# Conditioning rows and a short convolution, rearranged on TensorE in an eight-core decoder layer

## The chip, the cores and the metric

The kernel is one program that runs on all 8 NeuronCores of one Trainium2 chip, in two dies of four cores. The time is that of the slowest core, in device microseconds (us). The cores don't exchange data in the program: each reads the whole set of weights from HBM and produces its own 64 tokens.

## What is computed

One decoder layer for one sequence of 512 tokens of width 1024, all in float32. A conditioning vector `c` gives six groups of 1024 numbers (shift, scale and gate, twice); the mixer joins a short gated convolution and a state-space branch; a search over product keys then picks 16 experts for each of 8 heads and token. Cut to what matters here:

```python
c_act = jax.nn.silu(c)
cond = (c_act @ w_cond + b_cond)                # (1, 6 * 1024)
shift1, scale1, gate1, shift2, scale2, gate2 = jnp.split(cond, 6, axis=-1)
u1 = x * (1.0 + scale1) + shift1
proj = u1 @ w_in
sc_b, sc_c, sc_h, z, xbc, dt = jnp.split(proj, IN_SPLITS, axis=-1)
y_sc = sc_b * causal_dwconv(sc_c * sc_h, sc_conv_w)       # window of 3 tokens
y_sc = group_rms_norm(y_sc, sc_norm_w, SC_HEADS)
...                                             # xbc -> conv of 4 -> state-space scan -> y_ssm
mix = jnp.concatenate([y_sc, y_ssm], axis=-1) @ w_out
x = layer_norm(ALPHA * x + (1.0 + gate1) * mix, ln1_g, ln1_b)
u2 = x * (1.0 + scale2) + shift2                # -> queries -> top keys -> gathered experts
```

## The kernel before

Every engine has a hand-written stream of instructions, and semaphores join them; no scheduler changes the order. In the order of time a core does this:

- **Conditioning.** `w_cond` comes as 48 blocks of 128x1024 (512 KB each), eight for each of the six groups. DVE (VectorE) adds block times a column of `c_act` into a row sum (`cond_units`, L589 and L591), and `cond_columns` (L983) turns a group's sum into columns by 8 matmuls against a column of ones. Blocks 0 to 15 are held in ring slots of the big weight buffer and are loaded by SP (L253). The others go through a ring of four (`cond_raw`), loaded by GpSimd from the moment block 15 has been summed. The first 16 blocks are laid out so that blocks 0 to 7 give shift1 and scale1 for the first half of the channels, blocks 8 to 15 for the second half.
- **The big projection for the state-space branch.** TensorE multiplies 12 tiles of weights by the whole window of 512 tokens. Tiles 0 to 5 are done in two halves of the contraction (`half_tiles`, L1003): the halves q = 0, 1, 2 need only the first half of `xT` and the first columns, q = 3, 4, 5 need the second. Call q reads weight unit q // 2. Then come `dt_rows` (L1057) and the tiles 6, 10, 7, 11, 8, 9 (`xbc_tile`, L1013). A tile reuses the PSUM bank of an earlier tile, so it waits for DVE's convolution of that one (L634).
- **Short convolution and state-space products.** `token_pieces` (L1023) multiplies 66 tokens (64 own and two in front, for the window of 3) by 512 channels, four times; `paired_unit` (L1031) and `gate_units` (L1042) do 64 tokens on two column halves of the array at once, for `sc_b` and `z`. The short convolution goes in two halves of 512 channels, each with a product, a transpose, three taps, a norm. Between them stand the transposes of tokens (`x_tokens`, L1130), their products (`prior_cb` L1139, `prior_outputs` L1150) and `own_tokens` (L1159).
- **Output and queries.** `out_unit` (L1248) eight times, the first LayerNorm with the columns for shift2 and scale2 (L983), then `queries` (L1291) and the search for keys on DVE.
- **Experts.** 64 gathers of 1 MB each by GpSimd (L362), six in flight; DVE dots them with the tokens (L945), TensorE sums them (L1333).

The weights `w_all` come in 38 units of 1 MB, in a fixed order, issued by SP (`load_unit`, L234): units 0 to 3 into a buffer of their own, the others into a ring of ten slots, where unit n takes the place of unit n - 10. SP waits for that with the semaphore `piece`, which TensorE raises when a unit has been used: each call of `token_pieces` raises it piece by piece. Units 14 and 15 are an exception: they wait for piece 12, which is the end of the last `xbc_tile`. SP's queue is in order: a unit that has to wait holds all behind it. Units 6 to 17 are those of the short convolution, 18 to 21 of z, 22 to 29 of the output projection, 30 and 31 of the first queries.

## Time and profile before

| | us |
|---|---|
| median of 3 runs | 447.51 |
| all runs | 447.51, 448.4, 445.99 |
| profiled execution, its own time | 449.69 |
| span of its slowest core (core 0) | 448.0 |
| spans of the cores 0 to 7 | 448.0, 430.2, 433.4, 439.4, 437.6, 443.3, 447.3, 441.3 |

The span goes from the first to the last instruction of a core; the time of the execution holds 1.7 us around it. In the 448.0 us of core 0 TensorE is busy for 322.0, DVE for 256.0, GpSimd for 96.1 and ScalarE for 70.8. The DMA engines move 136.76 MB, at a mean of 305 GB/s. A matmul on float32 operands leaves two records in the trace, so the counts of records are twice those of the program's matmuls. In the rows PE is TensorE, POOL is GpSimd, ACT is ScalarE; "SPq" is the queue of SP.

### The profile page before, as it was taken

What the parts mean: (1) busy time and instruction counts of PE and PEld (TensorE: products, weight loads), DVE (VectorE), ACT (ScalarE), POOL (GpSimd) and SP (SyncE); (2) the same over time, 40 slices, a digit from 0 to 9 for tenths busy, and PEclk for the clock granted to TensorE, in tenths of its full rate; (3) what the DMA queues carried; (4) which work ended last, traced back from release to release, by engine and by line L of the source; (5) the groups of instructions that cost most, each with busy time, mean ns of one, the idle gap of its engine ahead of it and who ended that gap; (6) DMA issues with size and microseconds to landing.
All of it is one profiled execution on the core that took longest, in us unless ns stands there. A gap on an engine that the chain in (4) does not pass through costs nothing.

```text
span 448.0 us, 3476 instructions; the slowest of 8 cores (430.2 to 448.0 us)
## 1 busy us (share of the span) xinstructions
PE 322.0 (72%) x1124; PEld 120.6 (27%) x1124; DVE 256.0 (57%) x590; ACT 70.8 (16%) x165; POOL 96.1 (21%) x124
## 2 busy tenths in 40 slices
PE   0089899689999999998825658535493558775762
PEld 0054443265444534336411013000031001110101
DVE  1653413993951536624365885489853776374563
ACT  1000010543330101401220032000130002300001
POOL 6000201010110000000053224334133323253400
PEclk9999999958989999996875569655587665565555
DMA  6999999993499988799999999999979999999960
GB/s 192 332 322 315 308 351 335 337 320 111 141 304 328 354 302 293 246 330 344 356 309 337 339 347 328 331 334 341 370 241 339 331 334 366 315 290 326 403 285 23
DMA packets 24866, 136.76 MB, mean 305 GB/s; under 512 B 4616, under 2 KB 4744, under 8 KB 11408
## 3 DMA queue, kind: packets, MB, share of 16 engines
q0 software_dynamic: 13824, 83.89, 54.9%
q1 hardware_dynamic: 8928, 52.32, 34.6%
q10 hardware_dynamic: 2096, 0.32, 0.4%
q8 instruction: 9, 0.15, 0.1%
q14 instruction: 9, 0.07, 0.0%
HBM read 136.26 MB, written 0.26 MB: 305 GB/s over the span
## 4 chain that ended last, share of the span: by engine, by line
DMA 38%; PE 34%; DVE 12%; issue 6%; SPq 4%; POOL 3%; ACT 1%; POOLq 0%; DVEq 0%
DMA expert_rows<-in_uv,expert_index 20%; DMA cond_raw<-in_w_cond 8%; PE banks L1333 7%; PE banks L1023 7%; PE banks L1013 7%; DMA weights<-in_w_cond 6%; DMA weights<-in_w_all 5%; SPq L253 4%; PE banks L1291 4%; POOL expert_rows L362 3%; DVE cond_sums L591 2%; DVE conv_sums L634 2%; PE banks L1042 2%; PE banks L1031 2%; PE banks L1343 1%
## 5 line engine op out<-in xcount | busy, mean ns | idle before, releaser
L1333 PE MATMUL banks<-expert_rows,act_of_token 128*64 128x512 f32 x256 | 109.0, 962 | 82.0 <-DVE act_of_token L932 82.0
L945 DVE CUSTOM_DVE_ANT_0 expert_rows<-expert_rows,u_twice 128x1024 f32<-128x1024 f32 x64 | 78.3, 1224 | 53.3 <-DMA expert_rows<-in_uv,expert_index 52.9
L362 POOL DMA_INDIRECT expert_rows<-in_uv,expert_index x64 | 71.2, 1112 | 149.2 <-PE banks L1333 113.6
L1333 PEld LDWEIGHTS banks<-expert_rows,act_of_token 128*64 128x64 f32 x256 | 18.4, 187 | 165.5 <-DVE act_of_token L932 155.1
L253 POOL DMA_DIRECT2D cond_raw<-in_w_cond x32 | 17.3, 541 | 177.3 <-DVE cond_sums L591 139.2
L1003 PE MATMUL banks<-xT,early_weights 128*128 128x512 f32 x96 | 46.0, 644 | 2.8 <-DVE xT L624 2.8
L591 DVE SCALAR_TENSOR_TENSOR cond_sums<-cond_raw,c_act,cond_sums 128x1024 f32<-128x1024 f32 x28 | 35.8, 1279 | 12.5 <-DMA cond_raw<-in_w_cond 12.3
L548 ACT ACTIVATE act<-h 128x1 f32<-128x1 f32 x64 | 12.6, 201 | 147.8 <-DVE h L945 147.7
L1023 PE MATMUL banks<-weights,u_own 128*66 128x512 f32 x64 | 29.9, 623 | 0.0
L634 DVE SCALAR_TENSOR_TENSOR conv_sums<-banks,ssm_conv_w,conv_sums 128x511 f32<-128x511 f32 (+3 forms) x36 | 23.9, 670 | 9.5 <-ACT conv_sums L391 8.5
L932 DVE TENSOR_SCALAR act_of_token<-own_token,act,gates 128x64 f32<-128x64 f32 x64 | 20.4, 318 | 13.8 <-ACT act L548 11.1
L1003 PEld LDWEIGHTS banks<-xT,early_weights 128*128 128x128 f32 x96 | 19.7, 207 | 27.7 <-issue 25.1
L591 DVE SCALAR_TENSOR_TENSOR cond_sums<-weights,c_act,cond_sums 128x1024 f32<-128x1024 f32 x14 | 18.0, 1285 | 13.4 <-DMA weights<-in_w_cond 13.3
L983 PE MATMUL banks<-ones,cond_sums 128*128 128x1 f32 x64 | 10.2, 290 | 21.4 <-DVE cond_sums L591 21.4
L1013 PE MATMUL banks<-xT,weights 128*128 128x68 f32 (+1 forms) x64 | 19.6, 472 | 4.4 <-DVE conv_sums L634 4.4
L1291 PE MATMUL banks<-weights,u_T 128*64 128x512 f32 x64 | 20.1, 786 | 1.1 <-DMA weights<-in_w_all 1.1
L1013 PE MATMUL banks<-xT,early_weights 128*128 128x512 f32 x32 | 17.2, 698 | 2.9 <-DVE conv_sums L634 2.9
L983 PEld LDWEIGHTS banks<-ones,cond_sums 128*128 128x128 f32 x64 | 10.1, 248 | 22.7 <-issue 22.7
L1013 PEld LDWEIGHTS banks<-xT,weights 128*128 128x128 f32 x64 | 11.3, 226 | 13.2 <-issue 13.2
L1248 PE MATMUL banks<-weights,y_mix 128*64 128x512 f32 x64 | 14.1, 594 | 0.0
L724 DVE TENSOR_TENSOR x_weighted<-banks,state_weight 128x512 f32<-128x512 f32 (+1 forms) x8 | 5.1, 684 | 15.6 <-PE banks L1130 9.1
L1023 PEld LDWEIGHTS banks<-weights,u_own 128*66 128x66 f32 x64 | 9.0, 144 | 17.7 <-issue 17.6
(222 smaller groups left out, 277.0 us busy)
## 6 DMA issues: line engine op xcount, KB each, us to landing
weights<-in_w_all SPq DMA_DIRECT2D x34, 1024.0 KB, 18.9
cond_raw<-in_w_cond POOLq DMA_DIRECT2D x32, 512.0 KB, 10.5
weights<-in_w_cond SPq DMA_DIRECT2D x16, 512.0 KB, 17.3
early_weights<-in_w_all SPq DMA_DIRECT2D x4, 1024.0 KB, 27.7
xT<-in_xT SPq DMA_DIRECT2D x2, 1024.0 KB, 21.4
keys<-in_keysT SPq DMA_DIRECT2D x1, 1024.0 KB, 12.5
expert_rows<-in_uv,expert_index POOLq DMA_INDIRECT x64, 11.2
gate_rows<-in_b_cond SPq DMA_DIRECT2D x4, 128.0 KB, 25.0
```

Source lines behind the costliest of these rows:

```text
L253: eng.dma_start(cond_unit(i), a["w_cond"][i]).then_inc(cond_signal(i)[0], 16)
L362: pool.indirect_dma_start(uv[:, i % SLOTS, :], None, a["uv"], bass.IndirectOffsetOnAxis(ap=eidx[:, j, k:k + 1], axis=0))\
L591: ins = dve.scalar_tensor_tensor(out=o, in0=w, scalar=cact[:, 1, k:k + 1], in1=o, op0=ALU.mult, op1=ALU.add)
L634: ins = dve.scalar_tensor_tensor(out=o[:, lost:], in0=src, scalar=ssw[:, m, k:k + 1], in1=o[:, lost:], op0=ALU.mult, op1=ALU.add)
L932: dve.tensor_scalar(diag[:, i % 2, :], sel[:, :], acol[:, i:i + 1], gates[:, i // TOPK, i % TOPK:i % TOPK + 1], ALU.mult, ALU.mult)\
L945: dve.tensor_tensor_reduce(u, u, xd[:, :], 1.0, 0.0, ALU.mult, ALU.add, hcol[:, i:i + 1])\
L983: ins = pe.matmul(bank[7][:, c:c + 1], csum[:, g % 3, i * P:(i + 1) * P], ones[:, 0:1], start=True, stop=True)
L1003: ins = pe.matmul(bank[first + i][:, :], piece(q)[:, (4 * i + kk) * P:(4 * i + kk + 1) * P], xT[:, k, :], start=(k == 0), stop=(k == KD - 1))
L1013: ins = pe.matmul(bank[m % HALVED][:, 0:ts.stop - ts.start], piece(m)[:, k * P:(k + 1) * P], xT[:, k, ts], start=(k == 0), stop=(k == KD - 1))
L1023: ins = pe.matmul(o[0:rows, :], uo[:, k, SCR - rows:], piece(q0 + i)[:, kk * 512:(kk + 1) * 512], start=(k == 0), stop=(k == KD - 1))
L1291: ins = pe.matmul(bank[1][half(p), :], u2T[:, 4 * u + kk, :], unit(Q0 // 2 + 2 * j + u)[:, kk * 512:(kk + 1) * 512], start=(i + u == 0), s ...
L1333: ins = pe.matmul(bank[2][half(h), :], diag[:, i % 2, :], uv[:, i % SLOTS, D + h * 512:D + (h + 1) * 512], start=(i == 0), stop=(i == TILE ...
```

## The change

Four things are changed at once.

1. **First conditioning group.** DVE no longer sums the blocks 0 to 7. TensorE streams each block as it lands against a column of `c_act` (`first_rows`), in two column groups of the array, into rows of PSUM; ScalarE copies them (`rows_out`), and four small matmuls turn them into columns (`rows_to_columns`). `cond_used` now counts from block 8, and a new semaphore `direct` counts the first eight.
2. **Order of the first loads.** Weight unit 0 comes as two halves with a semaphore each. The blocks 8 to 15 follow it directly, then the second half of `xT`, then unit 1. Call q = 2 of `half_tiles` is moved behind the second group's columns.
3. **Short convolution at full width.** The 64 own tokens are done by `sc_own` on array halves, both halves of the channels at once, and 32 tokens in front, of which two are needed, by `sc_lead` on array quarters (c and h, two halves each). Product, transpose, taps and norm are then done once, for all 1024 channels. The units come in another order (`LOADED_AS`): those of c and h for the first half of the contraction are 6 to 9, for the second half 10 to 13, b is 14 to 17. `piece` is raised by 8 at the end of each `sc_lead`, and not by `sc_own`.
4. **Norm conditioning groups.** Behind unit 5 of the output projection `norm_rows` turns both sums into four rows by four matmuls on array quarters; ScalarE copies them, and four matmuls take the place of the sixteen of `cond_columns`.

```diff
-SCR = TOK + K_SC - 1
+LEAD = 32
+UO = LEAD + TOK
+SCP = TOK + K_SC - 1
...
+SC_UNITS, Z_UNITS = SC0 // 2, Z0 // 2
+LOADED_AS = tuple(range(SC_UNITS)) \
+    + tuple(SC_UNITS + 6 * h + 2 * r + second for second in range(2) for r in range(2) for h in range(2)) \
+    + tuple(SC_UNITS + 6 * h + 4 + second for second in range(2) for h in range(2)) \
+    + tuple(Z_UNITS + 2 * h + second for second in range(2) for h in range(2)) + tuple(range(OUT0 // 2, PIECES // 2 + 6))
...
+def summed(i):
+    return i - KD
...
-                load_unit(sp, 0)
-                load_cond(sp, KD, 4)
-                load_unit(sp, 1)
-                load_cond(sp, KD + 4, 4)
+                for h, done in enumerate((first_loaded, e_loaded[0])):
+                    sp.dma_start(piece(h), a["w_all"][0][:, h * D:(h + 1) * D]).then_inc(done, 16)
+                load_cond(sp, KD, KD)
                 load_x(1)
-                for n in range(2, UNITS):
+                for n in range(1, UNITS):
...
-                        sp.wait_ge(s["cond_used"], 2 * (slot_of(n) - HELD_FROM) + 2)
+                        held = 2 * (slot_of(n) - HELD_FROM) + 2
+                        sp.wait_ge(*((s["direct"], held) if held <= KD else (s["cond_used"], summed(held))))
...
+                def rows_out(signal, rows, o):
+                    act.wait_ge(*signal)
+                    act.activation(crows[0:rows, :], o[0:rows, :], ACT.Copy).then_inc(s["crow_out"], 1)
+                rows_out((s["direct"], KD), 2 * 32, bank[7])
...
-                    cond_units(KD * h, KD)
+                    if h:
+                        cond_units(KD, KD)
...
+                def first_rows():
+                    pe.wait_ge(s["cact"], 1)
+                    for k in range(KD):
+                        pe.wait_ge(h_loaded[k], 16)
+                        for h in range(2):
+                            ins = pe.matmul(bank[7][32 * h:32 * h + 32, :], cact[:, 1, k:k + 1].to_broadcast([P, 32]),
+                                            cond_unit(k)[:, h * 512:(h + 1) * 512], start=(k == 0), stop=(k == KD - 1))
+                        ins.then_inc(s["direct"], 1)
+                def rows_to_columns(n, rows, columns):
+                    pe.wait_ge(s["crow_out"], n)
+                    for j in range(4):
+                        ins = pe.matmul(columns(bank[7], j), crows[0:rows, j * P:(j + 1) * P], ident[0:rows, 0:rows:32],
                                         start=True, stop=True)
...
+                def norm_rows():
+                    pe.wait_ge(s["cond_used"], summed((SCALE2 + 1) * KD))
+                    for q in range(4):
+                        ins = pe.matmul(bank[1][32 * q:32 * q + 32, :], ones[:, 0:32],
+                                        csum[:, (SHIFT2 + q // 2) % 3, (q % 2) * 512:(q % 2 + 1) * 512],
+                                        start=True, stop=True)
+                    ins.then_inc(s["crow_mm"], 1)
...
-                def token_pieces(q0, o, rows):
-                    for i in range(4):
-                        unit_wait(pe, (q0 + i) // 2)
-                        for kk in range(2):
-                            k = 2 * i + kk
-                            ins = pe.matmul(o[0:rows, :], uo[:, k, SCR - rows:], piece(q0 + i)[:, kk * 512:(kk + 1) * 512],
+                def own(k):
+                    return uo[:, k, LEAD:]
+                def sc_own(second, r, o):
+                    for h in range(2):
+                        unit_wait(pe, SC_UNITS + 4 * second + 2 * r + h)
+                    for kk in range(4):
+                        k = 4 * second + kk
+                        for h in range(2):
+                            ins = pe.matmul(o[half(h), :], own(k),
+                                            unit(SC_UNITS + 4 * second + 2 * r + h)[:, kk * 512:(kk + 1) * 512],
                                             start=(k == 0), stop=(k == KD - 1))
-                        ins.then_inc(s["piece"], 1)
-                def paired_unit(n, o, left, k0):
-                    unit_wait(pe, n)
+                    ins.then_inc(s["sc_own"], 1)
+                def sc_lead(second):
                     for kk in range(4):
-                        ins = pe.matmul(o[half(kk % 2), :], left[:, k0 + kk, :], unit(n)[:, kk * 512:(kk + 1) * 512],
-                                        start=(k0 + kk < 2), stop=(k0 + kk >= KD - 2))
-                    return ins
-                def gate_units(i, done):
+                        k = 4 * second + kk
+                        for q in range(4):
+                            ins = pe.matmul(bank[6][32 * q:32 * q + 32, :], uo[:, k, 0:LEAD],
+                                            unit(SC_UNITS + 4 * second + q)[:, kk * 512:(kk + 1) * 512],
+                                            start=(k == 0), stop=(k == KD - 1))
+                    ins.then_inc(s["piece"], 8)
+                def paired_units(n, o, second):
                     for h in range(2):
-                        unit_wait(pe, Z0 // 2 + 2 * h + i)
+                        unit_wait(pe, n + 2 * second + h)
                     for kk in range(4):
-                        k = 4 * i + kk
+                        k = 4 * second + kk
                         for h in range(2):
-                            ins = pe.matmul(bank[6][half(h), :], uo[:, k, SCR - TOK:],
-                                            unit(Z0 // 2 + 2 * h + i)[:, kk * 512:(kk + 1) * 512],
...
-                paired_pieces(SC0 + 8, bank[6])
-                product_T(0)
+                sc_own(1, 0, bank[2])
...
+                    if n == KD - 3:
+                        norm_rows()
...
-                cond_columns(SHIFT2)
+                rows_to_columns(2, P, lambda o, j: o[:, SHIFT2 * KD:GATE2 * KD].rearrange("p (q j) -> p q j", j=4)[:, :, j])
                 halves_together(0)
-                cond_columns(SCALE2)
```

**SP's queue at the start**, where "weights<-in_w_cond" are the conditioning blocks, "xT" the halves of the tokens and "early_weights" the units 0 to 3. Before:

```order
L253 DMA weights<-in_w_cond 128x1024 x8
L268 DMA xT<-in_xT 128x2048
L234 DMA early_weights<-in_w_all 128x2048
L253 DMA weights<-in_w_cond 128x1024 x4
L234 DMA early_weights<-in_w_all 128x2048
L253 DMA weights<-in_w_cond 128x1024 x4
L268 DMA xT<-in_xT 128x2048
L234 DMA early_weights<-in_w_all 128x2048 x2
L234 DMA weights<-in_w_all 128x2048
```

Now:

```order
L267 DMA weights<-in_w_cond 128x1024 x8
L282 DMA xT<-in_xT 128x2048
L288 DMA early_weights<-in_w_all 128x1024 x2
L267 DMA weights<-in_w_cond 128x1024 x8
L282 DMA xT<-in_xT 128x2048
L248 DMA early_weights<-in_w_all 128x2048 x3
L248 DMA weights<-in_w_all 128x2048
```

Unit 1 (the second of "early_weights 128x2048") stood between the blocks 11 and 12; it now stands behind block 15 and the second half of `xT`.

**TensorE at the start**, where "128x512 x24" are three calls of `half_tiles`. Before:

```order
L983 MATMUL banks<-ones,cond_sums 128x1 x8
L1003 MATMUL banks<-xT,early_weights 128x512 x24
L983 MATMUL banks<-ones,cond_sums 128x1 x8
L1003 MATMUL banks<-xT,early_weights 128x512 x24
L1057 MATMUL banks<-xT,w_dt 16x512 x8
```

Now:

```order
L977 MATMUL banks<-weights,c_act 32x512 x16
L985 MATMUL banks<-identity,cond_rows 128x2 x4
L1026 MATMUL banks<-xT,early_weights 128x512 x16
L994 MATMUL banks<-ones,cond_sums 128x1 x8
L1026 MATMUL banks<-xT,early_weights 128x512 x32
L1082 MATMUL banks<-xT,w_dt 16x512 x8
```

Two calls instead of three stand ahead of the second group's columns, and 32 matmuls instead of 24 behind them.

**TensorE in the short convolution**, from the end of the last sums of decays. "66x512" is `token_pieces`, "64x512" from weights is a stream on array halves, "32x512" one on quarters, "identity,xb_channels" is `x_tokens`. Before:

```order
L1023 MATMUL banks<-weights,u_own 66x512 x8
L1092 MATMUL banks<-tokens_up_to,a_dt 64x64 x16
L1023 MATMUL banks<-weights,u_own 66x512 x8
L1130 MATMUL banks<-identity,xb_channels 128x128 x8
L1139 MATMUL banks<-c_channels,xb_channels 128x64 x6
L1139 MATMUL banks<-c_channels,xb_channels 64x64 x2
L1165 MATMUL banks<-c_channels,xb_channels 64x64 x2
L1130 MATMUL banks<-identity,xb_channels 128x128 x8
L1031 MATMUL banks<-weights,u_own 64x512 x8
L1172 MATMUL banks<-identity,sc_product 128x66 x4
L1150 MATMUL banks<-x_weighted,prior_cb 64x512 x4
L1130 MATMUL banks<-identity,xb_channels 128x128 x8
```

Now:

```order
L1051 MATMUL banks<-weights,u_own 64x512 x8
L1117 MATMUL banks<-tokens_up_to,a_dt 64x64 x16
L1051 MATMUL banks<-weights,u_own 64x512 x8
L1158 MATMUL banks<-identity,xb_channels 128x128 x8
L1167 MATMUL banks<-c_channels,xb_channels 128x64 x6
L1167 MATMUL banks<-c_channels,xb_channels 64x64 x2
L1193 MATMUL banks<-c_channels,xb_channels 64x64 x2
L1061 MATMUL banks<-weights,u_own 32x512 x16
L1158 MATMUL banks<-identity,xb_channels 128x128 x8
L1051 MATMUL banks<-weights,u_own 64x512 x8
L1178 MATMUL banks<-x_weighted,prior_cb 64x512 x4
L1158 MATMUL banks<-identity,xb_channels 128x128 x8
```

`sc_own` stands where the first, second and later `token_pieces` stood, and each `sc_lead` behind two of them.

## Rows read from the trace of the kernel before

**Rows 1.** Page of core 0: granted clock in tenths, and GB/s, in 40 slices of 11.2 us:

```profile
PEclk9999999958989999996875569655587665565555
...
GB/s 192 332 322 315 308 351 335 337 320 111 141 304 328 354 302 293 246 330 344 356 309 337 339 347 328 331 334 341 370 241 339 331 334 366 315 290 326 403 285 23
```

**Rows 2.** Spans and mean granted clock of the cores:

```profile
core 0: 448.0 us, clock 0.771
...
core 6: 447.3 us, clock 0.754
```

**Rows 3.** Chain of work that ended last, core 0: start us, us, what:

```profile
188.80 20.95 DMA weights<-in_w_all
```

**Rows 4.** Timeline of core 6, TensorE, first 120 us: start us, us, engine, line, what:

```profile
24.45 26.49 PE L1003 MATMUL banks<-xT,early_weights 128*128 128x512 f32 x48 [1.41 <-DVE xT L624]
50.77 1.85 PE L983 MATMUL banks<-ones,cond_sums 128*128 128x1 f32 x16
54.03 24.76 PE L1003 MATMUL banks<-xT,early_weights 128*128 128x512 f32 x48 [1.41 <-DVE xT L624]
78.72 2.29 PE L1057 MATMUL banks<-xT,w_dt 128*16 128x512 f32 x16
```

**Rows 5.** Timeline of core 0, TensorE, 53 to 98 us:

```profile
53.73 21.76 PE L1003 MATMUL banks<-xT,early_weights 128*128 128x512 f32 x48 [1.41 <-DVE xT L624]
...
91.71 3.65 PE L1013 MATMUL banks<-xT,weights 128*128 128x68 f32 x16 [4.43 <-DVE conv_sums L634]
```

**Rows 6.** Windows of core 0: stretch, length, busy of each engine, clock, DMA share, GB/s:

```profile
89.50:103.00 13.50, 11.29 (x35) 8.01 (x36) 10.89 (x18) 5.36 (x10) 2.11 (x4) 0.50 0.93 309
```

**Rows 7.** Second half of xT on core 6: its issue, and its landing:

```profile
L268 SPq DMA_DIRECT2D xT<-in_xT x1: 1597/1597/1597, 21.1 to 21.1; - x1
...
DMA to landing us min/median/max: 24.3/24.3/24.3
```

**Rows 8.** The same transfer on core 0, whose issue began at 23.7 us:

```profile
DMA to landing us min/median/max: 26.6/26.6/26.6
```

**Rows 9.** Windows of core 6, columns as in group 6:

```profile
121.30:132.00 10.70, 10.70 (x53) 3.84 (x52) 4.29 (x7) 2.30 (x4) 1.06 (x2) 0.84 0.98 302
...
139.60:154.00 14.40, 14.40 (x78) 7.03 (x78) 9.55 (x16) 1.76 (x4) 1.59 (x3) 1.00 0.98 345
154.00:182.00 28.00, 27.61 (x152) 11.24 (x152) 13.24 (x24) 5.61 (x11) 0.77 (x2) 1.00 0.93 301
182.00:208.00 26.00, 24.35 (x109) 12.10 (x105) 9.75 (x22) 4.37 (x9) 1.87 (x4) 0.76 0.94 306
```

**Rows 10.** Groups of TensorE on core 6, 121.2 to 182 us: busy us, mean ns:

```profile
L1023 PE MATMUL banks<-weights,u_own 128*66 128x512 f32 x64 | 29.9, 623 | 0.0
L1042 PE MATMUL banks<-weights,u_own 128*64 128x512 f32 x32 | 7.3, 598 | 0.0
...
L1130 PE MATMUL banks<-identity,xb_channels 128*128 128x128 f32 (+1 forms) x32 | 4.3, 277 | 0.0
...
L1139 PE MATMUL banks<-c_channels,xb_channels 128*128 128x64 f32 (+1 forms) x16 | 1.8, 261 | 0.0
```

**Rows 11.** Timeline of core 6, weight queue of SP, from 90 us:

```profile
118.54 8.46 SPq L234 DMA_DIRECT2D weights<-in_w_all  x3
```

**Rows 12.** Timeline of core 6, GpSimd queue, 94 to 200 us:

```profile
141.37 0.53 POOL L253 DMA_DIRECT2D cond_raw<-in_w_cond  x1 [16.39 <-DVE cond_sums L589]
```

**Rows 13.** Timeline of core 6, TensorE, 120 to 220 us:

```profile
121.29 8.78 PE L1023 MATMUL banks<-weights,u_own 128*66 128x512 f32 x16
...
188.28 10.73 PE L1248 MATMUL banks<-weights,y_mix 128*64 128x512 f32 x40
...
208.00 5.21 PE L1291 MATMUL banks<-weights,u_T 128*64 128x512 f32 x16 [1.13 <-DVE u_T L848]
```

**Rows 14.** The two weight units of the first queries on core 6: issue and landing:

```profile
L234 SPq DMA_DIRECT2D weights<-in_w_all x2: 1286/1360/1434, 182.8 to 184.1; - x2
...
DMA to landing us min/median/max: 19.3/21.0/22.7
```

267 lines of the change are left out of this document (127 added, 140 removed).

## The prediction, made before the changed kernel ran

> **What bounds the kernel now.** I read the slices of the page first [rows 1]. The DMA engines bring 300 to 350 GB/s in nearly every slice; the exceptions are the start, the slices 10 and 11 (111 and 141 GB/s, some 101 to 123 us) and one near 336 us. TensorE's clock is near full until about 200 us. So the kernel is bound by bytes, except in one trough in which TensorE is the only one at work. The trough is there because SP may load the units 14 and 15 only after piece 12, the end of the last tile of the big projection. The spans come next [rows 2]: two cores are slowest, core 0 with 448.0 and core 6 with 447.3 us, so a gain counts only if both have it. Late in the chain of core 0 stands a transfer of weights that lands at 209.75 us (188.80 + 20.95) [rows 3]: the first queries wait for unit 31. On core 6 unit 31 is issued at 184.1 and lands 22.7 us later, at 206.8 [rows 14], and the queries start at 208.0 [rows 13]. Behind them the gathers follow each other at DMA speed, so a core ends earlier by what its first queries start earlier. I therefore cut the core's time at two marks: S, the first matmul of the short convolution (121.3 us on core 6 [rows 13]), and the landing of unit 31, which is S + 85.5.
>
> **Early stage, up to S, core 6.** Now TensorE does 48 records of half tiles from 24.45 in 26.49 us, the columns in 1.85, waits for DVE, and does 48 more from 54.03 in 24.76 us, or 0.516 each [rows 4]. `first_rows` takes DVE's last sum and sixteen records off the way to the first tile: I put the first half tile at 23.4 instead of 24.45 (bounds 22.9, where `xT` sets it, and 25, if rows and copies run at half clock). Two calls are then 32 records, 32 x 0.53 = 17.0 us, to 40.4. The third needs unit 1, which now stands behind 16 conditioning blocks, both halves of `xT` and unit 0. These are the same bytes that now end with the second half of `xT`, issued at 21.1 and landed 24.3 us later, at 45.4 [rows 7]. I take 45.4 for unit 1. The second columns (1.85 us) fit into the gap before it, since their last block lands two megabytes earlier. From 45.4 there are 64 records: 64 x 0.516 = 33.0, to 78.4 us, where the rows have 54.03 + 24.76 = 78.8. So the earlier start is spent on a gap of 5 us: gain 0.4 us. Against it stands the clock after such a gap. On core 0, behind a wait of 4.43 us [rows 5], the stretch from 89.5 to 103 us ran at a granted clock of 0.50 [rows 6], the 1.2 GHz level. If the restart costs 1 to 2 us so, the end is 79.4 to 80.4; I take 79.4, so S moves 0.6 us later (bounds: 2 earlier, 5 later).
>
> The Trainium skill, "TensorE: Matmul & The Clock Gate", section "Why this matters for your kernels", says that idle gaps between bursts of matmuls bring the clock back to its lower level. The rows of core 0 agree; by this rule the 2 us above are the likelier end.
>
> **Early stage, core 0.** Here unit 1 would land at 23.7 + 26.6 = 50.3 us [rows 8]. The half tiles would end near 50.3 + 64 x 0.453 + 2 = 81.3 instead of 75.5, taking 0.453 from its own second run, 48 records in 21.76 us [rows 5]. But core 0 then waited twice for DVE's convolutions, which waited for blocks 16 to 19, and lost half its clock for 13.5 us. These four blocks are issued when block 15 is summed, and that comes some 5 us earlier, as unit 1 no longer stands ahead of it. So TensorE goes on without the gap: tiles 6 and 10 to 91, and from there at full clock, S at 119 to 121 instead of 126.8. Core 0 gains 6 to 7 us here, because it mends an accident of that core; core 6, which ran its big projection without that wait, gains nothing.
>
> **Middle stage, TensorE.** The four `token_pieces` are 64 records and 29.9 us [rows 10]; one call behind the decay sums is slow, 8.78 us [rows 13]. `sc_own` is four calls of 16 records on array halves. The nearest row is L1042, 32 records in 7.3 us [rows 10], so 3.65 each, 14.6 in all and 1.7 more for the slow clock at the front. `sc_lead` is twice 32 records in four column groups. Its nearest row is `dt_rows`, 16 records in four column groups in 2.29 us at core 6's lower clock [rows 4]; bounds per call are 3.65 (four groups side by side make as many streams as a call of `sc_own`) and 14.9 (none side by side, 32 x 29.9/64). As that row already shows four groups side by side, I take 3.7, 7.4 for both. b and z are as before. Halving the transposes and means saves about 2 us. Sum: 29.9 + 2 - 16.3 - 7.4 = 8.2 us less; z ends at S + 52.3 instead of S + 60.5 (the output starts at 181.8). DVE and ScalarE have the short convolution as one chain of some 8 us that starts at S + 39 and lies beside the streams of b and z.
>
> The Trainium skill, "TensorEngine Tiling (Array Packing)", section "Key Properties", says that a change of tiling mode drains TensorE, which speaks against streams on quarters between full-width ones. The row of `dt_rows` has 2.29 us where two streams of 512 columns would be 1.8 to 2.1, so at most 0.5 us for two changes; six more changes would make the sum 1.5 us worse for TensorE, beside the DMA work below.
>
> **Middle stage, DMA, which sets the end.** What counts is when slots come free. Now the units 16 to 19 go out one by one from S + 5 on, within the first 20 us, and GB/s stay at 302 and then 345 [rows 9, 11]. Then 154 to 182 us has 301 and 182 to 208 has 306. Against 345 the shortfalls are 10.7 x 43/345 = 1.3, 28 x 44/345 = 3.6 and 26 x 39/345 = 2.9, so 7.8 us of idle DMA. In the change `piece` stands still until the first `sc_lead` ends: 5.3 + 1.1 + 3.65 (`sc_own`, decay rows, `sc_own`) + 1.1 (x_tokens, 4.3/4) + 1.9 + 3.7 = 16.7, so units 16 to 19 all go out at S + 16.7. What is queued before is two units and four blocks, 4.2 MB or 12 us, which are through at about S + 11; one more block (now issued at 141.4, S + 20 [rows 12]) comes at S + 13. So DMA is idle for about 6 us there, which is new: core 6 loses what TensorE gains. From S + 18 on the queue is never empty: the second `sc_lead` ends at S + 33, b frees slots at S + 38 and S + 43, z at S + 48 and S + 52. Up to unit 31 there are 16 units, the keys, the residual and seven blocks, 21.8 MB; at 335 to 345 GB/s 63 to 65 us, and some 1.5 us to land. Unit 31 lands at S + 82.7 to S + 84.7, I take S + 83.5 instead of S + 85.5: 2.0 us gained on core 6. Core 0 had it at S + 82.9 and loses about 1.
>
> **The end of the stage.** The output projection gets its last unit only 9 us before unit 31 and ends with it near S + 78; `norm_rows` and the four small matmuls replace 2.0 and 3.6 us of columns, of which about 1 us was on the way. The queries are ready at about S + 84.5, level with unit 31. So this saving is hidden, and it costs nothing if the clock is low.
>
> **Sum.** Core 6: 447.3 + 0.6 - 2.0 = 445.9. Core 0: 448.0 - 6.5 + 1 = 442.5. The slowest core goes from 448.0 to 445.9, 2.1 less. The profiled execution is 449.7, or 1.7 around its span and 2.2 above the median of the runs; I take the difference to the median: 447.5 - 2.1 = 445.4, forecast **445.5 us**.
>
> **Rivals.**
> - *The streams pay on every core.* If unit 1 comes in time for the clock to stay up and the burst of four units doesn't leave DMA idle, the 7.8 us of shortfall go and nothing takes their place: 447.5 - 7 = 440.5. For it speaks that less TensorE work stands ahead of every slot behind S + 33; against it that `piece` stands still for 16 us.
> - *The gap for unit 1 takes over (slower).* If on the slowest core unit 1 lands as late as on core 0, at 50.3 instead of 45.4, and the restart is at half clock, S moves by 4.9 + 1 us more: 445.5 + 5.5 = 451. It decides from the point where unit 1 lands later than some 47 us on a core without core 0's later wait. For it speaks that the landing on core 0 was that late; against it that core 0 has that later wait to pay with.
> - *Quarters don't overlap, or drain.* Between 3 and 20 us more TensorE time in the middle, of which the slots see half: 447 to 455. `dt_rows` speaks against it.
> - *The rows do nothing*, since unit 31 decides anyway: 447.5. This is so if the gap in the middle is 8 us and not 6.
>
> **How the numbers follow.** About 0.5%, 2.2 us, is what a measurement of this kernel tells from no change. The forecast case (443.5 to 447.5) has 0.50, of which 0.18 lies under 445.3; streams that pay 0.20; the gap for unit 1 0.20; quarters 0.06; nothing 0.04. Faster is 0.18 + 0.20 = 0.38; within 0.5% is 0.32 + 0.04 = 0.36; slower is 0.26. Faster and slower hold more than half together, so the forecast's own range is 443.5 to 447.5; the range for 8 in 10 is 440 to 451.5.
>
> **What would show it.** The first half tile before 24 us on core 6; a gap of 3 to 6 us before the third call, ended by unit 1; half tiles ending at 79 to 80. The trough as deep as now, then DMA near idle from S + 11 to S + 18 and full behind it. `sc_lead` at 3.7 us per call, z ending near S + 52, the queries of core 6 at S + 83 to S + 85, and no core's first gather more than 3 us earlier than now except core 0's. I am wrong if the half tiles end before 77 or after 82 us on core 6, or if DMA stays full from S + 11 to S + 18.

## The result, and the profile after

The changed kernel takes **452.45 us** (median of 10 runs, 450.28 to 454.17). The kernel before, timed beside it, takes 449.82 us (10 runs, 445.99 to 454.3). The ratio is **1.0116 [1.0072, 1.0160]**: slower by 1.2%, where 0.5% faster was forecast, and above the range. In many executions of the experiments below, pairs of cores were granted a TensorE clock of 0.81 from some 55 us up to the gathers and ended some 20 us later; every span, mark and ratio given here leaves these disturbed cores and executions out, except where a ratio is said to hold them.

The page of the changed kernel, of core 5: granted clock and GB/s in 40 slices of 11.3 us.

```profile
PEclk9988788979989999886955659555596565585655
...
GB/s 223 296 336 322 322 333 326 329 338 159 154 277 198 329 340 332 342 353 340 329 323 333 340 337 283 310 341 342 338 260 307 337 337 348 322 286 333 346 310 24
```

Where [rows 1] have one trough there are two: slices 10 and 11 as before, and a new one in slice 13 (198 GB/s, some 135 to 146 us). The spans of the two slowest cores:

```profile
core 5: 450.7 us, clock 0.744
core 6: 450.6 us, clock 0.747
```

Core 0, slowest in [rows 2], now ends at 447.3. TensorE on core 6, from the start (start us, us, what), beside [rows 4]:

```profile
25.02 17.69 PE L1026 MATMUL banks<-xT,early_weights 128*128 128x512 f32 x32 [1.53 <-DVE xT L628]
45.27 2.26 PE L994 MATMUL banks<-ones,cond_sums 128*128 128x1 f32 x16 [2.56 <-DVE cond_sums L594]
50.30 33.00 PE L1026 MATMUL banks<-xT,early_weights 128*128 128x512 f32 x64 [2.77 <-DMA early_weights<-in_w_all]
83.24 2.30 PE L1082 MATMUL banks<-xT,w_dt 128*16 128x512 f32 x16
```

The third call is released by a weight transfer, not by DVE. That transfer, unit 1 on core 6, by its issue and landing:

```profile
L248 SPq DMA_DIRECT2D early_weights<-in_w_all x1: 1225/1225/1225, 23.6 to 23.6; - x1
...
DMA to landing us min/median/max: 26.7/26.7/26.7
```

It is issued at 23.6 and lands at 50.3. The half tiles end at 83.2 instead of 78.8, and the short convolution starts at 123.8 instead of 121.3. The groups of TensorE in the middle, core 6, 123.7 to 176 us (busy us, mean ns), beside [rows 10]:

```profile
L1051 PE MATMUL banks<-weights,u_own 128*64 128x512 f32 x64 | 14.6, 599 | 0.0
...
L1061 PE MATMUL banks<-weights,u_own 128*32 128x512 f32 x64 | 7.3, 595 | 0.0
```

Its timeline in the same place, and where it ends:

```profile
134.87 3.64 PE L1061 MATMUL banks<-weights,u_own 128*32 128x512 f32 x32
138.44 1.09 PE L1158 MATMUL banks<-identity,xb_channels 128*128 128x128 f32 x8
...
171.53 3.65 PE L1073 MATMUL banks<-weights,u_own 128*64 128x512 f32 x16
175.02 6.29 PE L1269 MATMUL banks<-weights,y_mix 128*64 128x512 f32 x24
...
186.29 2.89 PE L1269 MATMUL banks<-weights,y_mix 128*64 128x512 f32 x8 [2.04 <-DMA weights<-in_w_all]
...
208.77 3.69 PE L1313 MATMUL banks<-weights,u_T 128*64 128x512 f32 x10 [0.98 <-DMA weights<-in_w_all]
```

Each `sc_lead` is 3.64 us, and z ends at 175.2, S + 51.4. TensorE is 9 us ahead of where it was; the output projection now waits for weights, which it did not in [rows 13], and the queries start at S + 84.9, only 1.8 us sooner after S than before (208.0 - 121.3 = 86.7). The weight queue of SP on core 6, beside [rows 11], and the windows of the middle (columns as in [rows 6]: clock, DMA share and GB/s come last):

```profile
121.08 17.83 SPq L248 DMA_DIRECT2D weights<-in_w_all  x3
```

```profile
123.80:134.80 11.00, 11.00 (x96) 5.79 (x93) 6.42 (x11) 2.93 (x5) 1.05 (x2) 1.00 1.00 329
134.80:141.80 7.00, 7.00 (x57) 2.70 (x55) 3.55 (x6) 0.64 (x2) 0.53 (x1) 1.00 0.40 116
141.80:163.80 22.00, 22.00 (x142) 8.92 (x140) 9.63 (x15) 3.22 (x6) 1.58 (x3) 1.00 0.99 328
163.80:183.80 20.00, 20.00 (x114) 7.08 (x110) 12.15 (x16) 6.93 (x11) 2.24 (x4) 0.93 1.00 336
183.80:208.80 25.00, 14.62 (x60) 4.76 (x59) 4.83 (x16) 1.91 (x4) 0.00 (x0) 0.75 1.00 343
```

SP stands before unit 16 until 138.9, when the first `sc_lead` has ended, where it was through with three units at 127.0 in [rows 11]. From S + 11 to S + 18 DMA moves 116 GB/s, a third of its rate, and 328 to 343 from there on. The last two windows fill what was 301 and 306 in [rows 9].

**An account by bytes.** Every core moves 136.8 MB; at 345 GB/s, the best of [rows 9], that is 396.5 us. The rest of a span is shortfall: for a stretch, its length less its bytes over 345 GB/s. So 7.0 us at 116 GB/s fall short by 7.0 x 229/345 = 4.6. The table has it from the traces' transfer records, as means over the undisturbed cores of each profiled execution. Four groups of kernels ran together on one occasion each: before_bundled to after_split, rows_only to after_moved, before_again to conv_quarters, and the last two.

| kernel (cores) | S | shortfall to S+8 | S+8 to S+20 | S+20 to queries | queries to end |
|---|---|---|---|---|---|
| before (8) | 118.2 | 17.8 | 1.1 | 4.2 | 20.6 |
| after (8) | 119.7 | 19.5 | 4.7 | 2.0 | 23.4 |
| before_bundled (8) | 116.1 | 16.1 | 6.6 | 3.2 | 24.7 |
| before_loadorder (8) | 116.7 | 16.8 | 1.3 | 4.2 | 24.7 |
| after_oldload (8) | 119.6 | 19.8 | 4.4 | 2.3 | 24.9 |
| after_split (8) | 117.9 | 17.7 | 1.7 | 5.9 | 26.2 |
| rows_only (4) | 116.7 | 16.9 | 1.5 | 3.2 | 25.7 |
| conv_only (8) | 113.6 | 12.9 | 5.1 | 1.8 | 23.6 |
| after_split_half (4) | 116.1 | 16.1 | 1.4 | 0.6 | 24.2 |
| after_moved (6) | 116.8 | 16.3 | 3.9 | 1.8 | 23.2 |
| before_again (8) | 114.6 | 14.5 | 1.2 | 3.6 | 22.2 |
| after_quarters (4) | 116.4 | 16.3 | 1.1 | 1.2 | 22.6 |
| conv_quarters (8) | 113.6 | 13.3 | 1.6 | 1.4 | 22.2 |
| after_b (4) | 116.1 | 16.1 | 5.1 | 1.9 | 22.4 |
| rows_oldload (8) | 114.1 | 14.4 | 0.8 | 3.6 | 22.0 |

The first pair differs by 5.9 us in the mean span: 1.7 before S + 8, 3.6 in the new gap, 2.2 won behind it, and 2.8 in the gathers. The last term lies between 20.6 and 26.2 us over the table and differs by 1.6 between the two profiles of the kernel before, so I don't put it on the change.

### The profile page after: what moved, and what is told of

It is laid out like the page before. It is cut to its first block, busy times and chain, and to the rows that moved or that the text cites. A ratio compares the mean times of both kernels' runs of the same rounds, so it can differ in the third digit from the quotient of the medians.

```text
span 450.7 us, 3572 instructions; the slowest of 8 cores (440.6 to 450.7 us)
## 1 busy us (share of the span) xinstructions
PE 324.6 (72%) x1186; PEld 112.2 (25%) x1186; DVE 245.3 (54%) x574; ACT 71.7 (16%) x165; POOL 96.3 (21%) x124
## 4 chain that ended last, share of the span: by engine, by line
PE 39%; DMA 36%; DVE 10%; issue 5%; SPq 5%; POOL 3%; ACT 2%; POOLq 0%; DVEq 0%
DMA expert_rows<-in_uv,expert_index 22%; PE banks L1036 8%; PE banks L1026 7%; DMA weights<-in_w_all 6%; PE banks L1355 6%; DMA early_weights<-in_w_all 6%; SPq L267 4%; PE banks L1051 4%; PE banks L1313 3%; POOL expert_rows L376 3%; PE banks L1073 2%; DMA cond_raw<-in_w_cond 2%; PE banks L1061 2%; PE banks L1365 1%; DVE expert_rows L940 1%
## 5 line engine op out<-in xcount | busy, mean ns | idle before, releaser
L1355 PE MATMUL banks<-expert_rows,act_of_token 128*64 128x512 f32 x256 | 109.0, 961 | 86.9 <-DVE act_of_token L927 86.9
L940 DVE CUSTOM_DVE_ANT_0 expert_rows<-expert_rows,u_twice 128x1024 f32<-128x1024 f32 x64 | 78.4, 1225 | 58.2 <-DMA expert_rows<-in_uv,expert_index 57.7
L1026 PE MATMUL banks<-xT,early_weights 128*128 128x512 f32 x96 | 48.9, 676 | 5.0 <-DVE xT L628 2.7
L1026 PEld LDWEIGHTS banks<-xT,early_weights 128*128 128x128 f32 x96 | 20.6, 217 | 31.6 <-issue 25.9
L1269 PE MATMUL banks<-weights,y_mix 128*64 128x512 f32 x64 | 17.5, 684 | 5.9 <-DMA weights<-in_w_all 5.9
L1036 PE MATMUL banks<-xT,weights 128*128 128x68 f32 (+1 forms) x64 | 18.2, 442 | 0.0
L1036 PE MATMUL banks<-xT,early_weights 128*128 128x512 f32 x32 | 17.3, 704 | 0.0
L977 PE MATMUL banks<-weights,c_act 128*32 128x512 f32 x32 | 9.8, 711 | 9.9 <-DMA weights<-in_w_cond 9.9
L1051 PE MATMUL banks<-weights,u_own 128*64 128x512 f32 x64 | 16.3, 657 | 0.0
L1073 PE MATMUL banks<-weights,u_own 128*64 128x512 f32 x64 | 14.6, 597 | 0.0
L410 ACT ACTIVATE conv_sums<-banks,ssm_conv_w 128x512 f32<-128x512 f32 (+1 forms) x12 | 7.4, 623 | 41.1 <-PE banks L1026 21.2
L605 DVE TENSOR_TENSOR cond<-banks,b_cond 128x8 f32<-128x8 f32 x2 | 0.3, 167 | 23.5 <-PE banks L985 20.7
L594 DVE SCALAR_TENSOR_TENSOR cond_sums<-weights,c_act,cond_sums 128x1024 f32<-128x1024 f32 x7 | 9.0, 1284 | 6.2 <-DMA weights<-in_w_cond 6.0
L1036 PEld LDWEIGHTS banks<-xT,weights 128*128 128x128 f32 x64 | 10.1, 199 | 8.7 <-issue 8.7
## 6 DMA issues: line engine op xcount, KB each, us to landing
xT<-in_xT SPq DMA_DIRECT2D x2, 1024.0 KB, 19.8
```

The costliest lines, as they stand in the source:

```text
L594: ins = dve.scalar_tensor_tensor(out=o, in0=w, scalar=cact[:, 1, k:k + 1], in1=o, op0=ALU.mult, op1=ALU.add)
L940: dve.tensor_tensor_reduce(u, u, xd[:, :], 1.0, 0.0, ALU.mult, ALU.add, hcol[:, i:i + 1])\
L1026: ins = pe.matmul(bank[first + i][:, :], piece(q)[:, (4 * i + kk) * P:(4 * i + kk + 1) * P], xT[:, k, :], start=(k == 0), stop=(k == KD - 1))
L1036: ins = pe.matmul(bank[m % HALVED][:, 0:ts.stop - ts.start], piece(m)[:, k * P:(k + 1) * P], xT[:, k, ts], start=(k == 0), stop=(k == KD - 1))
L1051: ins = pe.matmul(o[half(h), :], own(k), unit(SC_UNITS + 4 * second + 2 * r + h)[:, kk * 512:(kk + 1) * 512], start=(k == 0), stop=(k == K ...
L1073: ins = pe.matmul(o[half(h), :], own(k), unit(n + 2 * second + h)[:, kk * 512:(kk + 1) * 512], start=(k == 0), stop=(k == KD - 1))
```

## The experiments

A ratio with an interval compares the slowest cores' times. A difference in us compares the mean span of the undisturbed cores with that of the kernel before, timed on the same occasion, with 95% bounds from the spread between pairs of cores. It stands alone where too few executions were left for a ratio.

### before_bundled: only the release of slots

```
-  sp.wait_ge(s["piece"], NXC if n - RING in (4, 5) else 2 * (n - RING) + 2)
+  sp.wait_ge(s["piece"], NXC if n - RING in (4, 5) else 20 if n < 20 else 28 if n < 24 else 2 * (n - RING) + 2)
```

> The kernel before, with only SP's waits changed: units 16 to 19 wait for piece 20 and units 20 to 23 for piece 28, as late in the middle stage as the changed kernel lets them go. No instruction of TensorE, DVE or ScalarE differs. Theory (the burst costs): DMA falls idle from S + 11 to S + 18, unit 31 lands 4 us later against S, time 1% above the kernel before, 454 against 449.8. Rival (the transfers are hidden, DMA catches up before unit 31): 449.8.

Measured: 1.0124 [1.0073, 1.0175]. The queries move to S + 88.1 in the mean, from S + 83.7 in the first profile of the kernel before. A window of its core 7, S + 8 to S + 20:

```profile
125.90:137.90 12.00, 12.00 (x83) 6.46 (x82) 3.20 (x6) 1.70 (x4) 0.00 (x0) 1.00 0.41 152
```

No work of any engine is changed, and a loss as large as that of the change is there; the gap is somewhat deeper than in the change (6.6 us short against 4.7), as the first release comes later (S + 17 on core 7, S + 14.7 on core 6 of the change). Releasing units 16 to 19 late and together costs by itself.

### before_loadorder: only the order of the early loads

```
-  load_unit(sp, 0)
-  load_cond(sp, KD, 4)
-  load_unit(sp, 1)
-  load_cond(sp, KD + 4, 4)
+  load_unit(sp, 0)
+  load_cond(sp, KD, KD)
   load_x(1)
...
-  for q in range(HALVED // 2):
+  for q in range(HALVED // 2 - 1):
       half_tiles(q)
   pe.wait_ge(s["cond_out"], 1)
   cond_columns(SECOND)
+  half_tiles(HALVED // 2 - 1)
```

> The kernel before, with only the order of the first loads changed as in the change: blocks 8 to 15 and the second half of xT ahead of unit 1, third call of half tiles behind the second group's columns. DVE still sums the first group. Theory (the gap costs): TensorE waits for unit 1 until 45 to 48 us with 64 records still to do, half tiles end 2 to 4 us later, time 452.5 against 449.8. Rival (the gap is paid by a later wait): 449.8.

Measured: 1.0008 [0.9986, 1.0029]. The gap for unit 1 is there, on core 0:

```profile
50.12 30.09 PE L1001 MATMUL banks<-xT,early_weights 128*128 128x512 f32 x64 [4.02 <-DMA early_weights<-in_w_all]
```

The half tiles end at 78.4 in the mean. Yet S is only 0.6 us later than in before_bundled, with the old order on the same occasion (116.7 and 116.1), and the slowest core's time is the same within 0.3%, as the rival had it. In the mean of the cores the timed runs do show a cost: +1.3 us (± 0.6).

### after_oldload: the change with the old order of loads

```
-  load_cond(sp, KD, KD)
-  load_x(1)
-  for n in range(1, UNITS):
+  load_cond(sp, KD, 4)
+  load_unit(sp, 1)
+  load_cond(sp, KD + 4, 4)
+  load_x(1)
+  for n in range(2, UNITS):
...
   half_tiles(1)
+  half_tiles(2)
   pe.wait_ge(s["cond_out"], 1)
   second_columns()
-  half_tiles(2)
```

> The changed kernel with one part undone: unit 1 stands between the blocks 11 and 12 again, and the third call of half tiles ahead of the second group's columns, as in the kernel before. Rows by TensorE, short convolution and release of slots as changed. Theory (two costs, the gap ahead of unit 1 and the burst of slots): the gap before the third call goes, S comes 2 to 3 us earlier on every core, time 0.5% below the changed kernel (about 450.0 where that has 452.5 and the kernel before 449.8). Rival 1 (all of the loss is in the middle): S earlier, but the time stays at 452.5. Rival 2 (all of the loss is the gap): 447 or less, since the middle is then a gain.

Measured: 1.0073 [1.0035, 1.0110]. The half tiles end at 73.9 instead of 79.8, and S comes at 119.6 all the same, which neither the theory nor a rival expected: the tiles behind wait for DVE's convolutions there (1.95 and 2.74 us on core 5). The gap in the middle is there (4.4 us), and so is most of the loss.

### after_split: the release two by two, paid with streams

`sc_lead` takes two quarters at a time, right behind the `sc_own` of the same units: four calls of two streams side by side instead of two calls of four.

```
-  def sc_lead(second):
+  def sc_lead(second, r):
...
-          for q in range(4):
+          for q in (2 * r, 2 * r + 1):
...
-      ins.then_inc(s["piece"], 8)
+      ins.then_inc(s["piece"], 4)
...
   sc_own(0, 0, bank[2])
   decay_rows()
+  pe.wait_ge(s["gate_out"], 1)
+  sc_lead(0, 0)
...
   sc_own(0, 1, bank[3])
+  sc_lead(0, 1)
```

> The changed kernel with the tokens in front done in four calls of two array quarters, each right behind the own tokens of the same two units, and piece raised by 4 at each, so that units 16 and 17 are released at about S + 10 instead of S + 16.5, units 18 and 19 near S + 17. TensorE does 7 us more streams for it (four calls of 3.65 us instead of two). Theory (idle DMA in the middle costs): DMA has no near-idle stretch from S + 11 to S + 18, unit 31 lands 3 to 5 us earlier against S, time 448.5. Rival (TensorE's work in the middle decides): 7 us more of it, time 455 or more. Rival (neither): 452.5.

Measured: 1.0129 [1.0081, 1.0177], which is the 455 or more of the rival and not the 448.5 of the theory. Two windows of its core 4, S + 8 to S + 20 and S + 20 to S + 60:

```profile
123.70:135.70 12.00, 12.00 (x71) 5.02 (x68) 1.72 (x3) 0.51 (x2) 0.00 (x0) 1.00 0.99 302
135.70:175.70 40.00, 38.63 (x226) 14.86 (x228) 17.75 (x27) 6.43 (x13) 2.11 (x4) 1.00 0.90 301
```

The gap is gone, and the time is not better: z now ends at S + 61.0, so every slot behind S + 20 comes free late (5.9 us short instead of 2.0). This run alone could be read as "the gap does not matter". It moves two things at once, the release and TensorE's work. The next two leave the work about as long as it was.

### after_split_half: the same release at unchanged TensorE work

Each call of after_split does its first 256 of 512 columns only. The kernel leaves out half of the leading tokens' products, so its output is not that of the layer; it serves for the timing alone.

```
-  ins = pe.matmul(bank[6][32 * q:32 * q + 32, :], uo[:, k, 0:LEAD],
-                  unit(SC_UNITS + 4 * second + q)[:, kk * 512:(kk + 1) * 512],
+  ins = pe.matmul(bank[6][32 * q:32 * q + 32, 0:256], uo[:, k, 0:LEAD],
+                  unit(SC_UNITS + 4 * second + q)[:, kk * 512:kk * 512 + 256],
```

> The changed kernel with sc_lead in four calls right behind the sc_own of the same units, so that units 16 to 19 are released two by two from about S + 8, and with only the first 256 of its 512 columns: half of the leading tokens' products is left out, so that the four calls take no more TensorE time than the two of the change. Theory (joint release costs what the change loses): DMA stays near 300 GB/s from S + 10 to S + 20, z ends at S + 52 to 54, queries at S + 82 to 83.5, and 0.992 to 1.000 of before. Rival (the streams of the short convolution cost time in another way, or early stage and clock carry the loss): queries at S + 85 and 1.008 or more.

Measured: the queries at S + 80.2 in the mean of four cores (S + 85.0 in the change), earlier than expected, and +0.9 us (± 1.0) against before, at the upper end of what was expected. Windows of its core 1, S + 8 to S + 20 and from there to the queries:

```profile
125.20:137.20 12.00, 12.00 (x84) 6.34 (x82) 5.07 (x8) 1.04 (x3) 0.53 (x1) 1.00 0.98 324
137.20:197.90 60.70, 51.86 (x310) 20.66 (x306) 26.89 (x46) 11.94 (x21) 3.82 (x7) 0.96 1.00 341
```

### after_moved: the release 3 us earlier

Each `sc_lead` stands right behind the second `sc_own` of its units.

```
   sc_own(0, 1, bank[3])
+  pe.wait_ge(s["gate_out"], 1)
+  sc_lead(0)
   x_tokens(0)
   prior_cb()
   own_cb()
-  pe.wait_ge(s["gate_out"], 1)
-  sc_lead(0)
...
   sc_own(1, 1, bank[3])
+  sc_lead(1)
   prior_outputs(2)
   x_tokens(3)
-  sc_lead(1)
```

> The changed kernel with each sc_lead right behind the second sc_own of its units instead of behind the token and prior products: slots are released some 3 us earlier at the same work. Theory (DMA idles until the release): idle stretch 3 us shorter, queries at S + 83 to 84, 1.003 to 1.009 of before. Rival (moment of release does not matter): 1.0116, queries at S + 85.

Measured: queries at S + 83.6 (six cores), +2.6 us (± 0.9), or 0.6%. On core 3 the stretch from S + 8 has 253 GB/s:

```profile
124.70:136.70 12.00, 12.00 (x92) 6.00 (x92) 5.26 (x8) 1.24 (x3) 1.05 (x2) 1.00 0.86 253
```

This kernel differs from the change only in the place of the two calls. With the first release at S + 14.7 (the change), some 3 us earlier (this kernel) and from about S + 8 on (after_split_half), the queries come at S + 85.0, 83.6 and 80.2: the sooner the release, the sooner the queries.

### rows_only and conv_only: the two halves of the change

rows_only is the kernel before with parts 1, 2 and 4 of the change (`first_rows`, load order, `norm_rows`); conv_only is the change with those three undone. In short, from the change to conv_only, whose edit of the load order is that of after_oldload:

```
-  first_rows()
   pe.wait_ge(s["consts"], CONSTS)
-  rows_to_columns(1, 2 * 32, ...)
+  cond_columns(FIRST)
   half_tiles(0)
   half_tiles(1)
+  half_tiles(2)
...
-  norm_rows()
...
-  rows_to_columns(2, P, ...)
+  cond_columns(SHIFT2)
   halves_together(0)
+  cond_columns(SCALE2)
```

> The kernel before with the rows for the first and norm groups and the new load order, and with its own short convolution, so units 16 to 19 are released one by one. Theory (the loss of the change is only in how the slots are released in the middle): as the kernel with the new load order alone, 0.998 to 1.003 of before, queries at S + 83 to 84, S between 115 and 118 us in the mean of the cores. Rival (the rows lower TensorE's clock early and move S by some 3 us): S at 119 to 120 us and 1.005 to 1.008. Rival (the rows pay): 0.994 or less.

> The change's short convolution alone, with the columns and the load order of the kernel before. Theory (the late and joint release of units 16 to 19 carries the whole loss): 1.008 to 1.014 of before, as in the kernel before with bundled waits, queries at S + 85 or later, DMA at about 200 GB/s or less from S + 10 to S + 20. Rival (the rows carry half of it through S): 1.003 to 1.007, with S at 116 to 117 us.

Measured: conv_only 1.0081 [1.0044, 1.0118], or +3.7 us (± 1.0). rows_only has a ratio of 1.069 [1.0628, 1.0753], which holds the disturbed cores; its undisturbed ones are at +2.8 us (± 1.1), more than its theory allowed, with S at 116.7 and the middle as in the kernel before (1.5 and 3.2). conv_only has S at 113.6, the gap in the middle (5.1) and the queries at S + 86.9. So the convolution's part alone loses nearly as much as the whole change (+3.9 in after_b below), in the middle, and the other parts alone lose some 2 to 4 us, most of it ahead of S + 8. The two add up to 6.5 us, more than the change loses, so the runs give each part's cost by itself and no share of the whole; why they don't add up stays open. On core 3 of conv_only, which ends last with 446.0, the gap is deepest:

```profile
126.60:138.60 12.00, 12.00 (x92) 5.83 (x90) 5.22 (x11) 1.28 (x3) 0.53 (x1) 1.00 0.24 81
```

### after_quarters, conv_quarters: another packing of the leading streams

If release is the cause, four streams side by side must come from **two** units, not four. So each call takes the two units of one matrix, with even and odd rows on quarters of their own. A bank then holds two partial sums per half; the transposes bring them next to each other, and DVE adds them. A second bank and a second copy are needed, nothing is left out, and there are as many streams of 512 columns as in the change. The edit moves a little more than the release: four more small matmuls and one adding, `prior_cb` ahead of the first `x_tokens`, and some waits.

```
+  def sc_lead(second, r):
+      for turn in range(2):
+          for q in range(4):
+              kk = 2 * turn + q % 2
+              ins = pe.matmul(bank[(6, 5)[r]][32 * q:32 * q + 32, :], uo[:, 4 * second + kk, 0:LEAD],
+                              unit(SC_UNITS + 4 * second + 2 * r + q // 2)[:, kk * 512:(kk + 1) * 512],
+                              start=(second + turn == 0), stop=(second + turn == 2))
+      ins.then_inc(s["piece"], 4)
...
   sc_own(0, 0, bank[2])
   decay_rows()
+  pe.wait_ge(s["gate_out"], 1)
+  sc_lead(0, 0)
   pe.wait_ge(s["conv"], ORDER.index(9) + 1)
   sc_own(0, 1, bank[3])
...
+  pe.wait_ge(s["pcb_out"], 1)
+  sc_lead(0, 1)
```

after_quarters is the change with this; conv_quarters is conv_only with it; conv_quarters_loadorder is conv_quarters with the new order of loads and no rows; before_again is the kernel before, profiled on the same occasion.

> The kernel before once more, for a profile from the same chip as the three beside it. As in its first profile: queries at S + 83 to 85 in the mean of the cores, z ending at S + 60, DMA above 300 GB/s from S + 10 to S + 20, ratio 1.00. If the queries come at S + 86 or later here, the loss read from the first pair of profiles was partly chance.

> The changed kernel with the same leading streams packed in another way: the four array quarters take the two units of one matrix, even and odd rows of them apart, and the small transposes bring the two partial sums to one adding. Nothing is left out, TensorE has the same number of streams, and units 16 to 19 are released two by two from about S + 8. Theory (late joint release is what the change loses in the middle): DMA at 290 GB/s or more from S + 10 to S + 20, queries at S + 80 to 82, 0.992 to 1.002 of before. Rival (the loss lies in the rows, the clock or the length of the short convolution's chain): queries at S + 84 or more, 1.008 or more.

> The same packing, with the columns and the load order of the kernel before. Theory (the gap for unit 1 in the new load order costs some 3 us at S): S 2 to 4 us earlier than in the two kernels with the new load order, 0.984 to 0.994 of before, the fastest of all. Rival (S does not depend on the early stage's order): as the other two, within 1 us at S.

> The same packing with the columns of the kernel before and the new load order: no rows. Theory (the load order moves S, the rows do not): S and time within 1 us of the changed kernel with the new packing. Rival (the rows lower the clock): S earlier than there by 2 us or more, and level with the kernel with the old order.

Measured: before_again has its queries at S + 82.7 and z at S + 59.3. after_quarters: 0.0 us (± 1.2) against before, queries at S + 80.5. conv_quarters: **0.9913 [0.9884, 0.9941]**, 0.9% faster than the kernel before, queries at S + 81.1. In both z ends later than in the change (some S + 55 against S + 52), and the queries still come 4 us sooner: it is not TensorE's work that they waited for. The windows of after_quarters, core 2, S + 8 to S + 20 and S + 20 to S + 60:

```profile
125.10:137.10 12.00, 12.00 (x84) 5.90 (x82) 4.98 (x8) 0.97 (x3) 0.53 (x1) 1.00 0.97 322
137.10:177.10 40.00, 38.63 (x246) 15.26 (x244) 20.00 (x28) 10.55 (x18) 3.05 (x6) 1.00 1.00 341
```

The same windows of conv_quarters on its slowest core, 2, and its TensorE there:

```profile
121.80:133.80 12.00, 12.00 (x82) 5.83 (x78) 5.35 (x8) 0.65 (x2) 0.82 (x2) 1.00 0.97 315
133.80:173.80 40.00, 38.63 (x246) 15.24 (x242) 20.59 (x28) 10.54 (x18) 3.00 (x6) 1.00 1.00 342
```

```profile
119.17 1.92 PE L1072 MATMUL banks<-weights,u_own 128*32 128x512 f32 x16 [0.61 <-DVE gate_rows L614]
121.02 3.65 PE L1062 MATMUL banks<-weights,u_own 128*64 128x512 f32 x16
...
127.75 1.92 PE L1072 MATMUL banks<-weights,u_own 128*32 128x512 f32 x16
```

The first slots come free at 121.1, S + 7.3, instead of S + 14.7 on core 6 of the change. DMA is full in both windows. That is what the change was after, and it pays 3.5 us (434.8 against 438.3) without the rows and the new load order. With these, in after_quarters, the 3.5 us are lost again, 2.8 of them at S (116.4 against 113.6).

conv_quarters_loadorder says little: all cores of its profile were disturbed, and the few that were not in the timed runs give -1.1 us (± 1.6), between the other two.

### rows or load order: after_b, rows_oldload, loadorder_b

after_b is the change again; loadorder_b is before_loadorder again; rows_oldload is rows_only with the old order of loads (the edit of after_oldload). All three ran on one occasion, on which the kernel before had a mean span of 436.9 us; the nearest profile of it is before_again (438.3 there).

> The changed kernel once more, on the same chip as the two beside it. As in its first profile: half tiles ending 5 us later than in the kernel before, S 2 to 3 us later, queries at S + 85 or a little less, 1.008 to 1.016 of before.

> The kernel before with the rows for the first and norm groups only, in its own load order and with its own short convolution. Theory (the new load order delays S, the rows do not): S within 1 us of the kernel before (113 to 116 us in the mean of the cores), 0.995 to 1.003. Rival (the rows themselves delay S, through the clock): S 2 to 3 us later than the kernel before, 1.004 to 1.008.

> The kernel before with the new load order only, again, on this chip. Theory (load order delays S): half tiles end at 78 instead of 73 us, S 2 to 3 us later than the kernel before, 1.000 to 1.006. Rival (only the rows delay S): S within 1 us of before.

Measured: after_b +3.9 us (± 0.7), or 0.9%, S at 116.1 and queries at S + 85.2. rows_oldload 1.0059 [1.0016, 1.0101], in the mean of the cores +1.4 us (± 0.8), S at 114.1. loadorder_b: no mark, since all cores of its profile were disturbed, and +0.5 us (± 1.3).

TensorE of before_again, core 4, and then of after_b, core 0, both with S near 116.7:

```profile
52.47 20.84 PE L1003 MATMUL banks<-xT,early_weights 128*128 128x512 f32 x48 [1.41 <-DVE xT L624]
73.23 1.91 PE L1057 MATMUL banks<-xT,w_dt 128*16 128x512 f32 x16
...
87.45 9.49 PE L1013 MATMUL banks<-xT,early_weights 128*128 128x512 f32 x16
```

```profile
48.52 29.96 PE L1026 MATMUL banks<-xT,early_weights 128*128 128x512 f32 x64 [2.48 <-DMA early_weights<-in_w_all]
78.41 1.91 PE L1082 MATMUL banks<-xT,w_dt 128*16 128x512 f32 x16
...
90.12 7.13 PE L1036 MATMUL banks<-xT,early_weights 128*128 128x512 f32 x16
```

With the old order the half tiles end at 73.2, and the tiles behind them lose 5 us to waits and a lower clock (9.49 us for sixteen records that take 7.13 at full clock). With the new order they end at 78.4 and lose none of this. On these two cores S is level; in the mean of the cores it is 1.5 us later (116.1 against 114.6). In rows_oldload the mean is 114.1, so the rows alone don't move S, and the order of loads is what is left to do it. That is argued and not shown. It rests on an exclusion and on the last three occasions, where S is at 116.1 to 116.8 in five kernels with the new order and at 113.6 to 114.6 in four with the old one; the five all have the rows too, and disturbed cores beside those read, the load order alone was never profiled undisturbed there, and on the first occasion it moved S by no more than 0.6 us. The times say that both parts cost: the load order alone +1.3 us (before_loadorder), the rows alone +1.4 (rows_oldload), together +2.8 (rows_only). Why the rows cost, with a profile of rows_oldload that shows no loss (mean span 437.3, and 437.9 for before_again), stays open.

## Why the prediction was wrong

**What held.** `sc_lead` at 3.64 us per call (3.7 forecast), `sc_own` at 3.65, z at S + 51.4 on core 6 (S + 52.3), the old trough still there, a gap from S + 11 to S + 18 (at 116 GB/s, 4.6 us short, where 6 us of near idle DMA were forecast) with full DMA behind it, the queries at S + 84.9 on core 6 (S + 84.5), a gap before the third call, ended by unit 1. One of the prediction's own signs of being wrong showed: the half tiles of core 6 ended after 82 us.

The Trainium skill, "TensorEngine Tiling (Array Packing)", section "Key Properties", has it that changing the tiling mode drains TensorE. The rows of the change show no such price beyond the 0.1 us to which they can be read: `sc_lead` starts at 134.87, takes 3.64, and the next transposes start at 138.44. The estimate of 1.5 us made from it doesn't apply here.

**The sum by its terms**, on the two cores for which it was made, in us (measured from the profiles of the first pair):

| | core 6 forecast | core 6 measured | core 0 forecast | core 0 measured |
|---|---|---|---|---|
| S | +0.6 | +2.5 | -6.5 | -10.0 |
| S to the queries | -2.0 | -1.8 | +1 | +2.7 |
| queries to the end | 0 | +2.5 | 0 | +6.6 |
| span | -1.4 | +3.2 | -5.5 | -0.7 |

On core 6 the middle came out as forecast. What failed is that two cores of one profile were taken for the kernel, in the middle and at S, and that the stretch behind the queries was put at nothing.

**The step that failed most: the shortfalls of 7.8 us to be won.** They were read from core 6, and core 0 has the same (7.6); both came to S late and were the two slowest. The mean of the eight cores is 5.3 (1.1 + 4.2), and the six other cores have 4.5. What the change takes away behind S + 20 is 2.2 us in the mean (4.2 to 2.0), and the gap it adds is 3.6 (1.1 to 4.7). The gap was forecast a little too large, at 6; what it replaces was read on the two cores that had most of it. Core 6 does gain 1.6, but core 0 loses 1.5 (7.6 to 9.1), and the six others go from 4.5 to 6.5; one of them, core 5, is now the slowest (5.0 to 7.0, and its queries from 202.7 to 208.6). So in the middle the change costs 1.4 us in the first pair, and 2.2 by before_again (4.8) and after_b (7.0), where core 6 was to gain 2.0. That the release does this is shown by before_bundled, where it alone is changed, and borne out by after_moved and the two kernels with quarters.

**The second: unit 1 at 45.4, S 0.6 later.** On core 6 the transfer landed at 50.3, and the half tiles ended at 83.2 instead of 79.4, S at 123.8: 2.5 later, not 0.6. Here, too, one core stood for all. On the eight cores of the kernel before, the second half of `xT`, behind the same bytes, landed between 44.9 and 50.3, in the mean at 46.7; core 6 with its 45.4 was early, and core 0 [rows 8] was the latest. In the change unit 1 landed between 46.7 and 50.3, in the mean at 47.7, and now core 6 was the latest. So "the same bytes" was right to 1 us in the mean and off by 4.9 on the core that was looked at. The Trainium skill, "DMA: Bandwidth & Descriptors", section "Two DMAs through the same engine are not ordered", says that nothing orders transfers across the 16 DMA engines; no run here shows how much of this spread comes from that.

Two smaller terms of this stage were off as well. The first half tile came at 25.0 on core 6, not at 23.4: the small matmuls of the rows ended at 23.5, when `xT` landed too, and DVE's columns and its first piece of `xT` took the 1.5 us behind them. And the 1 us for a restart at a lower clock was counted twice, since the 0.516 us per record were taken from a stretch that had such a restart in it already. Windows of core 6, before and in the change, where the second run of half tiles starts (the clock is the third number from the end):

```profile
54.00:58.00 4.00, 3.97 (x6) 1.70 (x7) 2.47 (x7) 0.65 (x1) 0.53 (x1) 0.57 1.00 312
```

```profile
50.30:55.00 4.70, 4.70 (x6) 2.04 (x7) 0.48 (x2) 0.84 (x1) 0.00 (x0) 0.56 0.92 322
```

The 64 records took 33.00 us, 0.516 each. In the mean of the cores the half tiles ended 2.7 us later (77.1 to 79.8) and S came 1.5 us later, in the first pair as by before_again and after_b.

**The third: core 0's gain, and the gathers.** S did come 10 us earlier there (116.8 for 126.8), more than the 6 to 7 forecast. It mended one core of one execution. Which core comes so late is chance: in before_again S lies between 111.3 and 116.9 on all eight. And of the 7.3 us by which its queries came earlier only 0.7 reached the end, though the prediction has it that a core ends earlier by what its first queries start earlier. From the first queries to the end the cores of the kernel before take 234.4 to 241.5 us and those of the change 238.1 to 244.8, so for one core that step is good to some 5 us only. In the mean it is no cost of the change: before_again and after_b both take 240.6. A forecast for the slowest core has to be made of what is common to the cores, plus the spread.

**The sum.** By before_again and after_b: 1.6 us ahead of S + 8, 2.2 in the middle, 0.2 in the gathers, 4.0 in all, and the difference of mean spans in the timed runs is 3.9 (± 0.7), 0.9%. (The two profiles are of different occasions, on which the kernel before differs by 1.4 us.) The ratio of the times, 1.0116, holds that in its interval. The rival for the slower side, the gap for unit 1, had the size of the loss, 451, but not its place: the gap costs the smaller part, and the larger is the burst of four units, which stood in the prediction as a price that is paid back.

Against the figure forecast, 445.5, the time is 6.9 us too long. Of these, 2.3 are the baseline: the median of the three runs given, 447.5, was low against the 449.8 of ten, and the profiled execution, 449.7, had already said so. The other 4.6 are the 2.0 that were to be won and the 2.6 by which the medians differ the other way.

## What to carry to other kernels

- In a stage bound by bytes, count what a TensorE saving does to the **release of buffers**, not to TensorE. Here 9 us less TensorE time bought nothing while four buffers waited for one last reader. The same streams, grouped so that two buffers at a time are done with, turned 1.0081 into 0.9913.
- Read the size of a gain, and the landing of a transfer, on all cores. The slowest core of one profile is slow partly by chance, and what it has most of is what the next slowest core has not.
- A span taken apart into bytes at the best rate and shortfalls by stage shows in one row where a gain went. An experiment that moves the release and the work at once (after_split) shows neither.

## What the runs showed that I had not expected

- Going over to streams on array quarters and back costs nothing that these rows can show: 32 records take 3.64 us and 16 take 1.92, with neighbours of other shapes starting within 0.1 us.
- An earlier, gapless half-tile stage doesn't bring S forward by as much: 5 us at the end of the half tiles are nothing at S on the two cores shown and 1.5 us in the mean, since the tiles behind wait for DVE or lose clock when they come early, as [rows 5] and [rows 6] showed for one core.
- The gathers' stage, which no kernel here touches, has between 20.6 and 26.2 us of shortfall in the mean of the cores, which is as much as all the effects studied. Differences of under 1% need ratios from many runs; from two profiles alone the gathers would have been taken for half of the loss.
